# A two-layer hybrid encoder: up-projection evacuation in two parts, an opening with two meta transposes and half slabs, and an earlier signal in the gated heads

## The edit

Five things. (1) The meta tokens arrive as two 128x128 pieces (8 column blocks x 16 tokens on the partitions) and are transposed by 2 instructions, where 16 small ones were used; a pair of token columns takes 4 transposes, where it took 6. The meta columns get their gain, their split and their residual copy in instructions of their own. (2) The first slab is fetched and split in two halves, woven with the first two pairs of tokens. (3) The squares of the first norm are summed from the untransposed tokens by three ScalarE instructions behind the opening's loop, and VectorE spreads the sums over a diagonal; the sum over the partitions on TensorE, the root and the first evacuation come one slab later. (4) In the first up-projection of each layer ScalarE takes the late evacuation of the second group in two parts, behind the first and the second split of the next iteration, VectorE takes its second part one slab later, and the table of Silu is loaded right behind the root. (5) In a gated head VectorE signals behind the product of the low queries; the meta keys and two small copies come after the signal.

```diff
+        tok = sb("tok", [P, 2, D], at=zone)
+        tok_m = sb("tok_m", [P, 2, P], at=zone + 16 * TB)
+        meta_g = sb("meta_g", [P, KT, META], at=zone + 24 * TB)
+        ssq = sb("ssq", [P, 3], at=zone + 25 * TB)
+        squared = sb("squared", [P, 2, D], at=zone + 30 * TB)
+        squared_m = sb("squared_m", [P, 2 * P], at=zone + 26 * TB)
...
-        SOON = (0, 1, 3)
+        SOON = (1, 3)
...
+            def fetch_half(b):
+
+                g = gemms[0]
+                n = g["w"].shape[1]
+                src = bass.AP(g["w"].tensor, g["w"].offset + 2 * b * P * n + g["col0"], [[n, P], [n * P, 2], [1, 256]])
+                dst = raw[:, 0, 512 * b:512 * (b + 1)].rearrange("p (k c) -> p k c", k=2)
+                sp.dma_start(dst, src).then_inc(landed[0] if b else S("half_in"), 16)
+
             for p in range(KT // 2):
                 c0, n = 2 * p * P, 2 * P
-                sp.dma_start(tok[:, 1:3, c0:c0 + n],
+                sp.dma_start(tok[:, :, c0:c0 + n],
                              bass.AP(x.tensor, x.offset + c0, [[D, P], [P * D, 2], [1, n]])).then_inc(S(f"tok_in{p}"), 16)
+                if p < 2:
+                    fetch_half(p)
...
-                    act.dma_start(tok[0:META, 0, :], meta_tokens[:, :]).then_inc(S("meta_in"), 16)
+                    for j in range(2):
+                        act.dma_start(tok_m[:, j, :], bass.AP(meta_tokens.tensor, meta_tokens.offset + j * D // 2,
+                                                              [[P, KT // 2], [D, META], [1, P]])).then_inc(S("meta_in"), 16)
...
+            def evac(g, i, grp, part=None):
 
                 if g["evac"] != "conv":
                     return
                 c = i + g["c0"]
                 o0 = META if g["t0"] else 0
-                if grp == 0 and not (isinstance(c, int) and c == 0):
-                    act.wait_ge(S("mid_done"), c * 2)
-                act.wait_ge(S("u_ready"), c * 2 + (grp + 1))
-                for m in range(2):
-                    mt = i * 2 + (grp * FT + g["f0"] + m)
-                    ins = A(acc[:, grp, m, o0:T], un[:, grp, m, o0:T], ACT.Identity,
-                            bias=conv[:, g["layer"], 3, bass.ds(mt, 1)], scale=conv[:, g["layer"], 1, bass.ds(mt, 1)])
-                ins.then_inc(S("conv_mid"), 1)
-                if grp == 1:
+                if part != 2:
+                    if grp == 0 and not (isinstance(c, int) and c == 0):
+                        act.wait_ge(S("mid_done"), c * 2)
+                    act.wait_ge(S("u_ready"), c * 2 + (grp + 1))
+                    for m in range(2):
+                        mt = i * 2 + (grp * FT + g["f0"] + m)
+                        ins = A(acc[:, grp, m, o0:T], un[:, grp, m, o0:T], ACT.Identity,
+                                bias=conv[:, g["layer"], 3, bass.ds(mt, 1)], scale=conv[:, g["layer"], 1, bass.ds(mt, 1)])
+                    ins.then_inc(S("conv_mid"), 1)
+                if grp == 1 and part != 1:
...
+                        if rest and s < 2:
+                            evac(g, 0, 1, s + 1)
                         if late:
-                            if s in late:
+                            if s in late and not (late[s] and g["evac"] == "conv"):
...
+                    if g["evac"] == "conv":
+                        body(1, g, 2, rest=True)
+                        start = 2
...
+            def square_tokens(b):
+
+                if b == 0:
+                    for p in range(KT // 2):
+                        act.wait_ge(S(f"tok_in{p}"), 16)
+                A(squared[:, b, :], tok[:, b, :], ACT.Square, accum_out=ssq[:, b:b + 1]).then_inc(S("ssq_ready"), 1)
...
+                if n in (1, 3):
+                    A(eps[:, 3:4], eps[:, 0:1], ACT.Silu)
...
+            first_half(0)
             for p in range(KT // 2):
                 first_high(p)
+                if p == 0:
+                    act.wait_ge(S("meta_done"), 2)
+                    A(act_hi[:, :, :, 0:META // 2], parted(meta_g[:, :, :]), ACT.Copy).then_inc(S("meta_hi"), 1)
+                    first_half(1)
                 if p in (1, 3, 5):
                     first_weights((p + 1) // 2)
                 if p % 2 == 0 and p:
                     fill_odd(p - 1)
-                if p in (3, 5, 7):
-                    act.wait_ge(S("h_dve"), (p - 1) // 2)
-                    act.wait_ge(S("h_act"), (p - 1) // 2)
-                    square((p - 3) // 2)
             hi(gemms[0], 0, 4)
             fill_odd(7)
-            act.wait_ge(S("h_dve"), 4)
-            act.wait_ge(S("h_act"), 4)
+            act.wait_ge(S("meta_in"), 32)
+            A(squared_m[:, :], tok_m[:, :, :].rearrange("p j d -> p (j d)"), ACT.Square, accum_out=ssq[:, 2:3]).then_inc(S("ssq_ready"), 1)
+            square_tokens(0)
+            square_tokens(1)
...
-                        if rest and s == 0:
+                        if rest and s == 1:
...
+            def spread_squares():
+
+                dve.wait_ge(S("ssq_ready"), 3)
+                r = sq[:, 0, :]
+                V.tensor_reduce(r[:, 0:META], ident[:, :].rearrange("p (k t) -> p t k", t=META), AX.X, ALU.add)
+                V.tensor_scalar(r[:, META:META + P], ident[:, :], ssq[:, 0:1], None, ALU.mult)
+                link(V.tensor_scalar(r[:, META + P:T], ident[:, :], ssq[:, 1:2], None, ALU.mult))
+                V.tensor_scalar(r[:, 0:META], r[:, 0:META], ssq[:, 2:3], None, ALU.mult).then_inc(S("ssq_spread"), 1)
...
-                        meta_start(hd, a, lq, lk)
+                        V.tensor_copy(qv[:, 2 * hd:2 * hd + 2, 2:4], lq[:, :, Q0:META])
                         link(V.tensor_tensor(rq, lq, a[0], ALU.mult))
-                        link(V.tensor_tensor(lq, lq, a[1], ALU.mult))
+                        V.tensor_tensor(lq, lq, a[1], ALU.mult).then_inc(S("gl_up"), 1)
+                        meta_keys(hd, a, lk)
+                        dve.wait_ge(S("gl_up"), n + 1)
                         V.tensor_copy(qv[:, 2 * hd:2 * hd + 2, 4:5], lq[:, :, Q0:Q0 + 1])
-                        V.tensor_copy(qv[:, 2 * hd:2 * hd + 2, 5:6], rq[:, :, Q0 + 1:META]).then_inc(S("gl_up"), 1)
+                        link(V.tensor_copy(qv[:, 2 * hd:2 * hd + 2, 5:6], rq[:, :, Q0 + 1:META]))
...
+            first_half(0)
+            dve.wait_ge(S("par_evac"), 1)
+            dve.wait_ge(S("meta_done"), 1)
+            gains = vec[:, V_MIX:V_MIX + KT]
+            V.tensor_tensor(meta_g[:, :, :], meta_ps, bcast(gains, META, 2), ALU.mult).then_inc(S("meta_done"), 1)
             for p in range(KT // 2):
                 first_low(p)
+                if p == 0:
+                    dve.wait_ge(S("meta_done"), 2)
+                    V.tensor_copy(h[:, :, 0:META], meta_ps)
+                    dve.wait_ge(S("meta_hi"), 1)
+                    V.tensor_tensor(act_lo[:, :, :, 0:META // 2], parted(meta_g[:, :, :]), act_hi[:, :, :, 0:META // 2].bitcast(F32),
+                                    ALU.subtract).then_inc(S("meta_ready"), 1)
+                    first_half(1)
...
+                        halved = isinstance(n, int) and n == 0 and s == 0
+                        if halved:
+                            pe.wait_ge(S("meta_ready"), 1)
+                            pe.wait_ge(S("split_half"), 1)
+                        else:
+                            pe.wait_ge(S("split_done"), n * 8 + (s + 1))
                         pairs = [(m, k) for m in range(2) for k in range(kc)]
                         if opening:
                             pairs = [(m, k) for k0_ in (0, 2) for m in range(2) for k in (k0_, k0_ + 1)]
                         for j, (m, k) in enumerate(pairs):
                             if opening and j % 4 == 0:
                                 pe.wait_ge(S("act_ready"), k0 + k + 2)
+                            if halved and j == 4:
+                                pe.wait_ge(S("split_done"), 1)
...
-                    for tt, (t0, tn) in enumerate(TILES):
-                        ins = tr(ps[:, PAIR_BANK[p] + k % 2, t0:t0 + tn], tok[0:tn, tt, k * P:(k + 1) * P], ident[0:tn, 0:tn])
+                    for b in range(2):
+                        ins = tr(ps[:, PAIR_BANK[p] + k % 2, b * P:(b + 1) * P], tok[:, b, k * P:(k + 1) * P], ident[:, :])
                     ins.then_inc(S("xT_done"), 1)
+
+            def turn_meta():
+
+                pe.wait_ge(S("meta_in"), 32)
+                for j in range(2):
+                    ins = tr(ps[:, 1, j * P:(j + 1) * P], tok_m[:, j, :], ident[:, :])
+                ins.then_inc(S("meta_done"), 1)
...
+            turn_in(0)
+            turn_meta()
+            turn_in(1)
+            turn_in(2)
```

More of the change, by code:

```diff
@@ L178, in build @@
         gate_b = sb("gate_b", [GATES, 1])
-        eps = sb("eps", [P, 3])
+        eps = sb("eps", [P, 4])
         ntmp = sb("ntmp", [P, 4, T])
@@ L258, in build @@
         sq = sb("sq", [P, KT, T], at=zone + 48 * TB)
-        tok = sb("tok", [P, 3, D], at=zone)
+        tok = sb("tok", [P, 2, D], at=zone)
```

(107 more changed lines are left out.)

## The computation

```python
def _rms(x, gain):
    xf = x.astype(jnp.float32)
    y = xf * lax.rsqrt(jnp.mean(xf * xf, axis=-1, keepdims=True) + EPS)
    return (y * gain.astype(jnp.float32)).astype(x.dtype)

def _conv_ffn(h, w_up, conv_w, conv_b, w_down):
    u = h @ w_up
    up = jnp.pad(u, ((0, 0), (1, 1), (0, 0)))
    acc = conv_b
    for i in range(CONV_W):                       # 3 taps over the tokens
        acc = acc + up[:, i:i + t] * conv_w[i]
    g, val = jnp.split(acc, 2, axis=-1)
    return (jax.nn.silu(g) * val) @ w_down        # 2048 -> 2 x 5632 -> 2048

    h = jnp.concatenate([meta, x], axis=1)
    for i in range(DEPTH):                        # 2
        hn = _rms(h, norm_mix[i])
        h = h + (_even_mixer(hn, ...) if i % 2 == 0 else _odd_mixer(hn, ...))
        h = h + _conv_ffn(_rms(h, norm_ffn[i]), ...)
    return h[:, N_META:]
```

## Baseline

| | |
|---|---|
| time, median of 3 | 2315.56 us (2314.69 to 2316.64) |
| the profiled execution | 2316.01 us, its span 2314.3 us |
| granted TensorE clock | 1.00 over the span |
| PE busy | 2295.9 us (99%) |
| DVE, ACT, POOL busy | 1628.8 (70%), 1199.7 (52%), 93.0 us (4%) |
| DMA | 182 GB/s, 57.4% of 16 engines on the weight queue |
| the chain that ended last | PE 96%, DVE 2%, ACT 1%, issue 1% |

### Its profile

One profiled execution on the slowest core, in us unless ns is written; L12 is line 12 of the kernel. 1 busy time (PEld: TensorE's weight loads), 2 busy tenths in 40 slices (PEclk: granted clock), 3 DMA queues, 4 the chain that ended last, 5 costly groups with the idle time before them and its releaser, 6 DMA issues.

```text
span 2314.3 us, 50382 instructions
## 1 busy us (share of the span) xinstructions
PE 2295.9 (99%) x19178; PEld 2253.5 (97%) x19178; DVE 1628.8 (70%) x2370; ACT 1199.7 (52%) x1699; POOL 93.0 (4%) x152
## 2 busy tenths in 40 slices
PE   8999999999999999999999999999999999999999
PEld 7999999999999999999999999999999999999998
DVE  6677676777755775677586877877777567767775
ACT  5567567554434444454467545455545444444443
POOL 1010012000000000000021010000000000000000
PEclk9999999999999999999999999999999999999999
DMA  6555665556565565565666544555566656566565
GB/s 199 164 162 158 170 170 153 182 182 191 184 203 181 186 192 187 188 196 182 194 181 183 157 122 133 155 191 186 179 214 194 202 188 200 189 210 190 192 205 168
DMA packets 431891, 420.34 MB, mean 182 GB/s; under 512 B 26162, under 2 KB 430940, under 8 KB 431740
## 3 DMA queue, kind: packets, MB, share of 16 engines
q1 hardware_dynamic: 418472, 415.52, 57.4%
q10 hardware_dynamic: 13284, 2.94, 1.1%
HBM read 416.31 MB, written 2.10 MB: 181 GB/s over the span
## 4 chain that ended last, share of the span: by engine, by line
PE 96%; DVE 2%; ACT 1%; issue 1%; DMA 0%; ACTq 0%; DVEq 0%
PE ps L1767 30%; PE ps L1765 27%; PE ps L1766 27%; PE ps L1763 6%; PE ps L2017 1%; DVE w_lo L1171 1%; PE ps L1844 1%; PE ps L1845 1%; PE ps L1802 0%; PE ps L2011 0%; PE ps L1971 0%; DMA tok<-in_meta_tokens 0%; PE ps L1890 0%; PE ps L1929 0%; ACT w_hi L663 0%
## 5 line engine op out<-in xcount | busy, mean ns | idle before, releaser
L1765 PE MATMUL ps<-act_hi,w_hi 128*128 128x272 f32 (+1 forms) x4864 | 1360.0, 280 | 3.9 <-DVE w_lo L1171 3.8
L1767 PE MATMUL ps<-act_hi,w_lo 128*128 128x272 f32 (+1 forms) x4864 | 1349.5, 277 | 0.0
L1766 PE MATMUL ps<-act_lo,w_hi 128*128 128x272 f32 (+1 forms) x4864 | 1349.4, 277 | 0.0
L1171 DVE TENSOR_TENSOR w_lo<-raw,w_hi 128x1024 fp32r<-128x1024 f32 (+1 forms) x800 | 947.9, 1205 | 450.8 <-ACT w_hi L663 419.0
L663 ACT ACTIVATE w_hi<-raw 128x1024 fp32r<-128x1024 f32 (+1 forms) x796 | 813.4, 1034 | 628.6 <-PE ps L1767 600.3
L1765 PEld LDWEIGHTS ps<-act_hi,w_hi 128*128 128x128 f32 x4864 | 924.0, 190 | 7.7 <-DVE w_lo L1171 4.9
L1766 PEld LDWEIGHTS ps<-act_lo,w_hi 128*128 128x128 f32 x4864 | 924.1, 190 | 0.6
L1767 PEld LDWEIGHTS ps<-act_hi,w_lo 128*128 128x128 f32 x4864 | 923.9, 190 | 0.0
L1767 PE MATMUL ps<-g_both,w_lo 128*128 128x272 f32 (+1 forms) x1408 | 388.4, 276 | 0.0
L1767 PEld LDWEIGHTS ps<-g_both,w_lo 128*128 128x128 f32 x1408 | 268.2, 190 | 0.0
L1763 PE MATMUL ps<-g_both,w_hi 128*128 128x512 f32 x676 | 222.2, 383 | 0.0
(11 more groups left out here) (330 smaller groups left out, 1216.0 us busy)
## 6 DMA issues: line engine op xcount, KB each, us to landing
raw<-in_ffn_w_up SPq DMA_DIRECT2D x352, 512.0 KB, 4.6
raw<-in_ffn_w_down SPq DMA_DIRECT2D x128, 512.0 KB, 4.4
raw<-in_ab_w_in SPq DMA_DIRECT2D x96, 512.0 KB, 3.8
raw<-in_c_w_in SPq DMA_DIRECT2D x96, 512.0 KB, 3.7
raw<-in_ffn_w_down SPq DMA_DIRECT2D x64, 384.0 KB, 3.8
raw<-in_ab_w_out SPq DMA_DIRECT2D x32, 512.0 KB, 3.6
raw<-in_c_w_out SPq DMA_DIRECT2D x32, 512.0 KB, 3.8
tok<-in_x SPq DMA_DIRECT2D x8, 256.0 KB, 6.9
```

What stands on the lines that cost most here:

```text
L1171: V.tensor_tensor(w_lo[:, s % 4, 0:kc * 256], raw[:, s % 4, 0:kc * 256], w_hi[:, s % 4, 0:kc * 256].bitcast(F32), ALU.subtract).then_inc(S ...
L1765: mm(o, wh, moving(xh, kk), start=(c == 0 and k == 0), stop=False)
L1766: mm(o, wh, moving(xl, kk), start=False, stop=False)
L1767: ins = mm(o, wl, moving(xh, kk), start=False, stop=end)
```

## Timing with the edit

New time over old: 0.9965, so close to no change.

The changed kernel takes 2307.55 us (median of six, 2305.99 to 2308.67), beside 2315.5 us for the kernel before (median of six, 2313.83 to 2317.05): a ratio of 0.9965, with a 95% interval of 0.9952 to 0.9977. That is 8.0 us or 0.35% faster. The profiled executions differ by 10.0 us, 2304.3 against 2314.3 us of span; that of the changed kernel is the fastest of its six (2305.99 us), that of the kernel before (2316.01 us) lies near the middle of its range.

What follows compares the result with a forecast made beforehand. The prediction took TensorE to bound the kernel; opening 4.3, first up-projections 3.0 and gated heads 2.6 us sum to 9.9 us off 2315.6, giving 2305.7 us, between 2301.5 and 2310.5 us.

Steps and rivals of the forecast that it cites:

- TensorE bounds the kernel, so only its idle time and its own instructions count.: Whole kernel: TensorE is busy 2295.9 of 2314.3 us, so only its idle time and own instructions can be saved.
- The first product 2 us earlier.: Opening: with 14 transposes ahead and a start on the real tokens, the first product comes 2 us earlier.
- Five later pairs with four transposes for six, 5 x 0.36 = 1.8 us.: Opening: five later token pairs drop from six to four transposes, saving 5 x 0.36 = 1.8 us.
- The wait for the sum of squares goes (1.4 us with the split behind it) and the long squares give 0.9 us back.: Opening: 0.9 us sum wait and 0.5 us of split waits go; squares ahead of the sixth slab's split cost 0.9 us.
- First up-projections, 3.0 us.: First up-projections: two split waits, about 3.2 of 3.8 us, shrink as late evacuation and VectorE work move; 3.0 us saved.
- Gated heads, 2 x 1.3 = 2.6 us.: Gated heads: two waits of 3.4 us together shrink as the signal precedes small copies and meta keys; 2.6 us saved.
- The way to a slower kernel, 6 to 8 us lost in the opening: Opening: late meta tokens and half slabs, squares delaying fifth to seventh splits, lose 6 to 8 us; about 2317 us, unlikely.

## Looking back

### Why the prediction was right in its sum and wrong in the terms

The main cause: the change made TensorE's path shorter in three places, by 4.84 us in the opening and layer 0's mixers, by 1.64 + 2.5 = 4.1 us in the two ConvFFNs with a first up-projection, and by 1.1 us in the gated heads, 10.1 us as summed from the profiles and 8.0 us in the medians (0.35%). Each share was shown, in one profiled execution, by taking that part alone back: with the old opening TensorE reached the sum of squares ahead of layer 0's up-projections 4.4 us later and took the same time for all the rest, with the old up-projections their two stretches grew by 4.1 us, and with the heads' old signal their old waits of 3.4 us came back and the new ones went. The medians do not separate the parts: with one part taken back they stood at 0.9961 to 0.9972 of the kernel before, with the whole change at 0.9965 (0.9952 to 0.9977).

The forecast was 2305.7 us with a range of 2301.5 to 2310.5 us; 2307.55 us was measured. The medians fell by 8.0 us, 1.9 us less than its sum of 9.9 us. The profiles' 10.0 us agree with the sum, but the profiled execution of the changed kernel was its fastest of six, and the terms erred both ways:

- **TensorE bounds the kernel, so only its idle time and its own instructions count.** Right. VectorE's busy time fell by 4.9 us and ScalarE's rose by 1.1 us, and the four stretches between fixed products of TensorE account for the whole difference (10.1 of 10.0 us).
- **The first product 2 us earlier.** Too much: it came 0.9 us earlier (10.67 for 11.58 us), and only 0.3 to 0.8 us earlier in five further executions with the same opening up to there (10.76 to 11.25 us). The step had taken the time to the first product as a row of transposes that could start with the real tokens. They did start at 4.20 us, but the other transposes stood behind those of the meta tokens in TensorE's order, and these could go only when the meta tokens had landed, at 7.90 us, a microsecond later than before. The meta tokens now arrive in two loads of 512-byte pieces, and the first slab in two halves beside them; which of the two delays them no run shows.
- **Five later pairs with four transposes for six, 5 x 0.36 = 1.8 us.** Mis-sized: the step of half a slab with its transposes fell from 2.45 to 1.83 us, 5 x 0.62 = 3.1 us. Two narrow transposes per pair put back alone gave the 2.45 us again and cost 2.6 us as measured, 3.1 us when the different start of that execution is allowed for. The row of 1.12 us for six had been divided evenly, but narrow and wide ones do not cost the same: beside its twelve products (1.39 us) the step held 1.06 us for the transposes before and holds 0.44 us now. So a 16-row transpose among wide ones costs (1.06 - 0.44) / 2 = 0.31 us, nearly three times a 128-row one (0.44 / 4 = 0.11 us); what makes it so dear no run shows.
- **The wait for the sum of squares goes (1.4 us with the split behind it) and the long squares give 0.9 us back.** Both steps happened, but the long squares took more than their 0.9 us: the new wait is 1.8 us, so this term gave about nothing for its 0.5 us. Between the last product of the fifth slab and the first of the sixth lay 2.36 us before (34.93 - 32.57, the sum's own product among them) and 2.08 us now (29.91 - 27.83), with that product to come one slab later. With the two squares moved behind the next splits the wait went and the kernel took 2305.6 us.
- **First up-projections, 3.0 us.** 4.1 us by the stretches. Half of the miss is how a wait is read: it is counted from the modelled end of the last matmul (0.28 us long) while matmuls start every 0.115 us, so each of the three waits hides 0.16 us. The gap in layer 0 that was shown as 1.38 us ran from a start at 479.02 to one at 480.68 us, 1.55 us more than a step. Which of the two edits carries it, the split evacuation or the table of Silu loaded early, no run shows.
- **Gated heads, 2 x 1.3 = 2.6 us.** The step that failed: the part brought 1.1 us. The signal did come earlier and the waits behind it went (3.4 us), but two waits of 1.6 and 0.8 us appeared at the level behind. The forecast asked what stood ahead of the signal and not what stood ahead of the signal after it: VectorE's block of work per head, from its first mask to its last copy, is still 4.03 us (4.18 before), and the next level needs all of it. The block did not even profit from having its 1.86 us product shortened to 0.72 us, since that product had been slow for a reason that lies outside it: GpSimd adds beside it (from 1375.40 us for 1.29 us, the product from 1375.41 us). Now the same adds fall on the meta keys, which take 1.35 us for 0.26 and 0.64 us for 0.19. With the adds moved 12 to 16 us later the block took 2.5 us, both new waits went and the heads took 1.6 us less, though in their new place the adds made a wait of 0.5 us of their own. On this the Trainium skill, in "SBUF — State Buffer", section "SBUF: two separate sides", says that VectorE and GpSimd share a pair of ports as an exclusive lock: a VectorE instruction with two SBUF inputs and a GpSimd one that reads SBUF do not share it, and the later one stands still until the other ends. The traces agree: in the changed kernel GpSimd's add ran from 1368.92 to 1370.33 us, and the scan pair that began at 1369.11 us ended at 1370.46 us, 0.13 us behind it.
- **The way to a slower kernel, 6 to 8 us lost in the opening through late loads and squares ahead of splits.** Both mechanisms were there, with about 1.0 us (the meta tokens' landing) and 1.8 us (the squares), well under half of what it would have taken.

That the sum was right is thus partly luck: the opening gave 0.5 us and the up-projections 1.1 us more than forecast, and the heads 1.5 us less. Of the opening's 4.84 us, 0.3 us is a draw: 12 of the first products ran at half pace in the profile before and 9 in the one after, 0.11 us each.

### What to carry to other kernels

When a signal is moved ahead of part of an engine's block, the wait goes to the next consumer of that block unless the block itself gets shorter; add up the block from signal to signal and look for what stretches it from outside. An instruction that is two or three times slower than its twin a row above is such a sign: look at what GpSimd does in the same microsecond before moving or splitting it. Moving GpSimd's work does not remove the stretch, it only chooses which instruction bears it, so it belongs beside one that nothing waits for. Small transposes can cost TensorE more than full ones, so their number counts; and a sum of squares taken in one long instruction saves nothing when it stands ahead of the one that TensorE waits for.

### What the runs showed of the hardware

TensorE's pace changes between executions of the same instructions. In the opening the products start every 0.23 us at first and every 0.115 us later, though the page has the granted clock at 1.00. The number of slow ones was 12 before and 9 after, 10 in the run with the old opening, and 20, 4, 4, 3 and 5 in the five others, whose opening is the changed kernel's up to there. Each costs 0.11 us, so from 3 to 20 is a difference of 1.9 us. The Trainium skill, in "TensorE: Matmul & The Clock Gate", section "What's actually happening", tells that the array runs at 1.2 or 2.4 GHz and that the number of slow first matmuls varies from run to run of one kernel; these traces agree, by the pace of the products (a factor of two) and by the counts of 3 to 20.

In two places of the kernel the clock fell in some executions. In three of the eight profiles (with the old up-projections, with GpSimd's sums moved, with the heads' old signal) it went down between 73 and 75 us, at or shortly behind the end of 24 transposes of 4x4 elements that take about 2 us, and cost 1.7 to 1.8 us up to the sum of squares ahead of layer 0's up-projections (that sum's shift, less the shift of the opening's own). The stretches of the run with the old up-projections (length, then busy us and instructions of PE, PEld, DVE, ACT and POOL, granted clock, DMA share, GB/s):

```profile
74.00:75.00 1.00, 1.00 (x8) 0.98 (x9) 0.00 (x0) 0.30 (x3) 0.28 (x1) 0.84 1.06 321
75.00:78.00 3.00, 3.00 (x15) 3.00 (x15) 1.23 (x1) 0.90 (x1) 0.05 (x1) 0.50 0.54 181
78.00:79.00 1.00, 1.00 (x10) 1.00 (x9) 0.00 (x0) 0.00 (x0) 0.00 (x0) 0.95 0.48 54
```

A granted clock of 0.50 is the lower of the two levels. The other five profiles run through the same place at 1.00. And waits of 1.7 and 1.8 us in the gated heads were followed by such a fall in one profile (about 1.4 us each) and not in another, that of the kernel before, with the same instructions there. So a wait of under 2 us can cost nearly twice its length, in some executions.

The medians carry these draws too. In the two later series the kernel before ran 24 times: the 9 executions with a mean granted clock of 1.000 took 2314.38 to 2317.25 us, the 15 with 0.998 or 0.999 took 2318.35 to 2321.87 us. Stretches between fixed products, where the clock is the same, agreed within 0.1 us in all traces with the same code there.
